# Stick-breaking attention: the low part of every third unit formed by TensorE and copied by ScalarE, the second output sum on GpSimd

## The diff under test

For every third unit (n % 3 == 2, 13 of 40) VectorE's subtraction is left out. PE transposes into a bank that it leaves open, later adds minus identity times the high part to it, and ScalarE copies the rest to `split` as the low part. PE does this matmul in the step in which it also does that unit's value products, which wait for ScalarE's copy. ScalarE makes the negated identity once, after the two table copies at the start of the stage, and PE waits for it ahead of its loop. The second output sum of each head goes from VectorE to GpSimd, two steps later.

```diff
-    KEEP, SCAN, MUL, TURN, HIGH, LOW, VALUES, Y_LOW = 1, 2, 3, 4, 5, 5, 6, 7
+    KEEP, SCAN, MUL, TURN, HIGH, LOW, MINUS, VALUES, Y_LOW, Y_SUM = 1, 2, 3, 4, 5, 5, 6, 7, 8, 9
...
+    BY_PE = [n for n in range(N) if n % T_BANKS == T_BANKS - 1]
+    BY_DVE = [n for n in range(N) if n not in BY_PE]
...
+        def wait_for_low(eng, n):
+
+            if n in BY_PE:
+                eng.wait_ge(low_copied, BY_PE.index(n) + 1)
+            else:
+                eng.wait_ge(low_made, BY_DVE.index(n) + 1)
...
+            nc.scalar.activation(minus_one[:, :], R["ident"][:, :], ACT.Copy, scale=-1.0).then_inc(minus_made, 1)
...
+                n = k - MINUS
+                if n in BY_PE:
+                    act.wait_ge(rest_made, BY_PE.index(n) + 1)
+                    nc.scalar.activation(split[:, n % SPLIT_RING, :, 1, :], ps_t[:, n % T_BANKS, :, :], ACT.Copy).then_inc(low_copied, 1)
...
                 n = k - LOW
-                if 0 <= n < N:
+                if n in BY_DVE:
...
                     dve.wait_ge(y_low_made, h + 1)
+                    at_least(dve, y_made, h)
                     nc.vector.tensor_tensor(y_sum[:, :, :, :], ps_y[0:HD, h % 2, :, :, :], y_low[:, :, :, :], ALU.add).then_inc(y_sum_made, 1)
-                    dve.wait_ge(y_sum_made, h + 1)
-                    to = R["y"][(h % 2) * HD:(h % 2 + 1) * HD, h // 2, :].rearrange("p (a b) -> p a b", a=2)
-                    nc.vector.tensor_tensor(to, y_sum[:, :, 0, :], y_sum[:, :, 1, :], ALU.add).then_inc(y_made, 1)
...
-            for k in range(MUL, N + MUL):
+            for k in range(MUL, N + Y_SUM + 1):
+                h = last_of_head(k, Y_SUM)
+                if h is not None:
+                    pool.wait_ge(y_sum_made, h + 1)
+                    pool.wait_ge(w_made, min(k - MUL, N))
+                    to = R["y"][(h % 2) * HD:(h % 2 + 1) * HD, h // 2, :].rearrange("p (a b) -> p a b", a=2)
+                    nc.gpsimd.tensor_tensor(to, y_sum[:, :, 0, :], y_sum[:, :, 1, :], ALU.add).then_inc(y_made, 1)
+                    pool.wait_ge(y_made, h + 1)
...
-                at_least(pe, low_made, n - T_BANKS + 1)
+                if n >= T_BANKS:
+                    wait_for_low(pe, n - T_BANKS)
                 for b in range(4):
-                    mm = pe.transpose(ps_t[:, n % T_BANKS, b, :], w[:, n % W_RING, b * P:(b + 1) * P], R["ident"][:, :])
+                    mm = pe.matmul(ps_t[:, n % T_BANKS, b, :], w[:, n % W_RING, b * P:(b + 1) * P], R["ident"][:, :], start=b == 0, stop=n in BY_DVE and b == 3, is_transpose=True, skip_group_check=True)
                 mm.then_inc(turned, 1)
+
+            def take_high(n):
+
+                pe.wait_ge(high_made, n + 1)
+                pe.matmul(ps_t[:, n % T_BANKS, :, :], minus_one[:, :], split[:, n % SPLIT_RING, :, 0, :], start=False, stop=True, skip_group_check=True).then_inc(rest_made, 1)
 
             def values(n):
                 h, kind = UNITS[n]
-                pe.wait_ge(low_made, n + 1)
+                wait_for_low(pe, n)
...
             pe.wait_ge(mask_made, 1)
+            pe.wait_ge(minus_made, 1)
             for k in range(N + VALUES):
...
                 if 0 <= n < N:
                     turn(n)
+                n = k - MINUS
+                if n in BY_PE:
+                    take_high(n)
                 n = k - VALUES
                 if 0 <= n < N:
                     values(n)
```

More of the change, by code:

```diff
@@ L1032, in phase_stick_breaking @@
         zeros = s.sb("zeros", [P, TG], F32R)
+        minus_one = s.sb("minus_one", [P, P], F32R)
         chunks = keep[3 * ROPE:P, :, :].rearrange("p a b -> p (a b)")
@@ L1043, in phase_stick_breaking @@
         mask_loaded, mask_made, zeros_made, ones_made = (s.sem(n) for n in ("mask_loaded", "mask_made", "zeros_made", "ones_made"))
-        half_made = s.sem("half_made")
+        half_made, minus_made = s.sem("half_made"), s.sem("minus_made")
+        rest_made, low_copied = s.sem("rest_made"), s.sem("low_copied")
         z_done, keep_made, sig_made, left_made, edge_made = (s.sem(n) for n in ("z_done", "keep_made", "sig_made", "left_made", "edge_made"))
```

## The program it belongs to

```python
z = einsum('bqhd,bkhd->bhqk', q, k) * SB_HEAD_DIM ** -0.5
log_keep  = where(strict, log_sigmoid(-z), 0.0)
log_later = cumsum(log_keep, axis=3, reverse=True) - log_keep
w = where(strict, exp(log_sigmoid(z) + log_later), 0.0)
y = einsum('bhqk,bkhd->bqhd', w, v)
```

## Where the time went without the edit

| what | value |
|---|---|
| median of 3 runs | 909.37 us (908.03 to 911.36) |
| profiled execution, its own time | 907.44 us |
| span of the slowest core in it | 905.9 us (cores 891.0 to 905.9) |
| PE busy over the span | 730.0 us, 81% |
| VectorE (DVE) busy | 536.2 us, 59% |
| ScalarE (ACT) busy | 394.1 us, 44% |
| GpSimd (POOL) busy | 314.4 us, 35% |
| mean granted TensorE clock of that core | 0.931 |

### Its profile

The page is one execution under the profiler, slowest core; times in us unless marked ns, Lnnn a source line. Parts: engine busy times, 40 slices in busy tenths (PEclk is TensorE's granted clock), DMA queues, the critical chain, the costliest instruction groups (busy, mean ns, idle before and its releaser), DMA issues. The chain is left out here.

```text
span 905.9 us, 13506 instructions; the slowest of 8 cores (891.0 to 905.9 us)
## 1 busy us (share of the span) xinstructions
PE 730.0 (81%) x4082; PEld 621.7 (69%) x4082; DVE 536.2 (59%) x810; ACT 394.1 (44%) x660; POOL 314.4 (35%) x214
## 2 busy tenths in 40 slices
PE   0478589999999999585487876999683998999992
PEld 0466468887887887485365655888562887999992
DVE  4954585677478374444399994777358254333326
ACT  2544134125124214444377662666533453555540
POOL 0534214014012105412086660232265594444420
PEclk9999889999999999686699997999896999999997
DMA  7955678367457477657699724361198245555501
GB/s 226 341 153 136 198 249 283 116 202 260 137 202 252 130 235 225 208 201 282 204 270 328 274 94 163 116 223 58 61 280 262 94 140 186 188 187 188 183 1 47
DMA packets 89367, 171.75 MB, mean 190 GB/s; under 512 B 4112, under 2 KB 55216, under 8 KB 86128
## 3 DMA queue, kind: packets, MB, share of 16 engines
q1 hardware_dynamic: 89296, 170.88, 58.2%
HBM read 129.71 MB, written 41.16 MB: 189 GB/s over the span
## 5 line engine op out<-in xcount | busy, mean ns | idle before, releaser
L1705 POOL TENSOR_TENSOR f_up_l<-f_up_raw,f_up_h 128x2048 fp32r<-128x2048 f32 x16 | 74.6, 4663 | 88.3 <-ACT f_up_h L1659 88.3
L1781 DVE TENSOR_TENSOR f_a_l<-f_act,f_a_h 128x256 fp32r<-128x256 f32 x32 | 29.7, 931 | 84.1 <-ACT f_a_h L1693 83.9
L105 PE MATMUL f_ps_u<-r_wk,f_up_h 128*128 128x256 f32 x256 | 73.0, 285 | 0.1
L106 PE MATMUL f_ps_u<-r_wk,f_up_l 128*128 128x256 f32 x256 | 72.8, 284 | 0.0
L107 PE MATMUL f_ps_u<-r_wk,f_up_h 128*128 128x256 f32 x256 | 72.8, 284 | 0.0
L1744 DVE TENSOR_TENSOR f_down_l<-r_down_raw,f_down_h 128x2048 fp32r<-128x2048 f32 x18 | 47.3, 2628 | 38.7 <-ACT f_down_h L1664 38.7
L105 PE MATMUL a_ps<-a_h_h,a_wk_h 128*128 128x512 f32 (+1 forms) x160 | 60.2, 376 | 6.3 <-POOL r_hq L710 4.5
L710 POOL TENSOR_TENSOR r_hq<-a_h_f,a_h_h 128x512 fp32r<-128x512 f32 (+1 forms) x32 | 36.3, 1147 | 79.1 <-ACT a_h_h L606 79.1
L710 POOL TENSOR_TENSOR k_lat_l<-a_h_f,k_lat_h 128x512 fp32r<-128x512 f32 (+1 forms) x11 | 12.2, 1133 | 142.7 <-ACT k_lat_h L606 142.7
L105 PE MATMUL a_ps<-k_wv_h,a_h_h 128*128 128x512 f32 (+1 forms) x144 | 57.3, 398 | 4.1 <-POOL k_wv_l L706 4.1
L106 PE MATMUL a_ps<-a_h_h,a_wk_l 128*128 128x512 f32 (+1 forms) x160 | 60.0, 375 | 0.0
(11 more groups left out here) (291 smaller groups left out, 2176.4 us busy)
## 6 DMA issues: line engine op xcount, KB each, us to landing
a_raw<-ada_later SPq DMA_DIRECT2D x32, 512.0 KB, 4.8
k_scratch<-k_keys SPq DMA_DIRECT2D x32, 512.0 KB, 3.9
v_scratch<-k_vals SPq DMA_DIRECT2D x32, 512.0 KB, 4.1
l_vpair<-v_scratch SPq DMA_DIRECT2D x8, 2048.0 KB, 10.0
f_up_raw<-w_up SPq DMA_DIRECT2D x16, 1024.0 KB, 5.5
r_down_raw<-w_down SPq DMA_DIRECT2D x16, 1024.0 KB, 6.0
a_x<-x SPq DMA_DIRECT2D x16, 512.0 KB, 9.0
b_ada<-ada_first SPq DMA_DIRECT2D x8, 1024.0 KB, 16.2
```

Source lines behind the costliest of these rows:

```text
L105: pe.matmul(out, wh, xh, start=first, stop=False)
L106: pe.matmul(out, wl, xh, start=False, stop=False)
L1705: nc.gpsimd.tensor_tensor(up_l[:, i % SLOTS, :, :], up_raw[:, i % SLOTS, :, :], up_h[:, i % SLOTS, :, :].bitcast(F32), ALU.subtract).then_ ...
L1781: nc.vector.tensor_tensor(a_l[:, f % 3, :], act2[:, f % 2, :], a_h[:, f % 3, :].bitcast(F32), ALU.subtract).then_inc(al_made, 1)
```

## On the chip

The edit cost 1.6% of the run time.

The change makes the kernel slower: the ratio to the kernel before is 1.0156 (95% interval 1.0106 to 1.0207), 14.2 us on 910 us. In two of the four executions of the changed kernel (median 928.50 us) one die was disturbed, and the ratio rests on the other two (922.34 and 926.19 us); the profiled execution took 922.34 us.

A forecast was written before the change was run, and what follows sets the result against it. VectorE was taken to set the stick-breaking stage's pace. Subtractions and sums gave -11.8 us, the hand-over +4 and the start +1.6: -6.2 us, all reaching the end, so 903 us, range 896.5 to 909.5.

The forecast's parts named there:

- The moved sum: Stick-breaking stage: eight second sums leave VectorE, 8.1 us of busy time, of which 0.4 us a head, 3.2 us, counts as real.
- Its reading that the sum contends with GpSimd: On VectorE the second sum, 1.011 us, contends with GpSimd in SBUF; moved to GpSimd, it will stretch scans there instead.
- The hand-over PE, ScalarE, PE: On 13 units PE's value products wait for ScalarE's copy in the same step: 0.3 us lost each, 4 us.
- VectorE's load set the pace before: In the stick-breaking stage, 452 to 552 us, VectorE is busy 96.17 of 100 us and sets the pace, 2.4 us a unit.
- the 13 subtractions: Stick-breaking stage: VectorE is relieved of 13 subtractions of 0.659 us each, a gain of 8.6 us.
- the start: Start of the stage: PE waits for the negated identity, so first scores and scan come 1.6 us later.
- The way to a slower kernel that the prediction named (912 us): Stick-breaking stage: PE stands through matmul and copy on 13 units, 12.9 us, and sets the pace, giving 912 us.

## Review

### Why the prediction was wrong

The prediction gave 903 us, a gain of 6 us; measured was a loss of 14.2 us, outside its range.

**The main cause is where the second sum stands in GpSimd's line.** For six of the eight heads it stands ahead of the product of a later head's tile (the sixth unit on). There GpSimd waited 15.7 us in all (up to 4.3 us) for VectorE's first sum, then summed for some 1.5 us, while the scan that the product needs was done. At the place looked at, the product started 6.2 us after its scan. With only the order on GpSimd turned round, product first and then the sum, the ratio fell from 1.0156 to 1.0021: 12.3 of the 14.2 us.

**The moved sum was counted as a gain, and this is the step that failed.** The prediction took it as 0.4 us a head off VectorE, 3.2 us, from busy times alone. Its reading that the sum contends with GpSimd was sound: it took 0.417 us on VectorE at best, of 1.011 us in the mean. Its error was to leave out what GpSimd would wait for. (The sum works on half of the elements of a subtraction in each partition, on a quarter in all.) Moved alone, it cost 3.2 us (ratio 1.0035); within the whole change it cost 15.2 us (with the sum left on VectorE the kernel ran at 0.9989). GpSimd had a third of its time free (busy 66.83 of 100 us), but it takes its instructions in order, and every tile's product lies between the scan and the transposes. A sum that depends on the end of the pipeline (value products, ScalarE's output copy, VectorE's first sum) was put in front of work at its head. This closed a loop, as the code and the waits have it: the product waits for the far end, PE's transposes wait for the product, and the far end for PE. The place alone is not enough for the whole loss, as the 3.2 us show; it takes the later value products and the hand-over of the low part with it.

**The hand-over PE, ScalarE, PE was misread.** The prediction had PE wait for ScalarE's copy within the step and took 0.3 us for each of 13 times, 4 us. The value products come one step later than their matmul, so PE waited 0.8 us for ScalarE's copy in the whole stage of core 6. What the hand-over does cost lies elsewhere. ScalarE's copy waited 10.6 us for the minus matmul, which PE does behind the transposes of a unit two later, so lateness of GpSimd's product reaches ScalarE's next copies sooner. The runs show the interplay, not this path of it: low parts by PE and ScalarE, the later start of 2.35 us included, are worth 4.3 us where the sum stays on VectorE, and cost 7.6 us where it stands ahead of the product on GpSimd (ratio 1.0156 against 1.0072, intervals that do not touch). That the path is this one is argued from the waits; no run took this wait away alone.

**Putting the value products one step later, for all units, was not seen.** Alone it costs 3.3 us (ratio 1.0036).

**VectorE's load set the pace before, and giving it less does help.** The prediction made it -8.6 us for the 13 subtractions, +4 for the hand-over and +1.6 for the start, -3.0 without the sum. Without the sum's move the kernel measured -1.0 us (interval -2.4 to +0.4): the stretch from first scan to last sum fell by 4.2 us, and the start took 2.35. The direction of this part held. The start was mis-sized by 0.75 us: PE's wait for the negated identity stands ahead of two matmuls with zeros that PE did at 445.93 us before, and the prediction counted from the scores at 446.49. The 13 subtractions bought what was counted, once the later value products are set apart: with these alone the stretch was 106.4 us, with the low parts by PE and ScalarE as well 97.9, which is 8.5 us less.

**The way to a slower kernel that the prediction named (912 us) did not happen:** it had PE set the pace, standing through matmul and copy. PE waited 0.8 us for the copy. PE was busy 77.43 of 100 us in the changed stage, as before (77.22).

**A rival that the runs rule out** is the ring of three buffers that hold the high and low parts. ScalarE's copy of the high part waited 21.1 us for value products in the changed kernel, but with four buffers the ratio stayed at 1.0132, and the waits moved to the transposes.

**TensorE's clock was lower in the changed kernel, and was not the main cause.** Over 452 to 552 us the mean granted clock of the eight cores was 0.92 to 0.98 before and 0.87 to 0.91 after. With only the sum moved it was 0.84 to 0.93, at a loss of 3.2 us; with the sum moved and the value products later 0.86 to 0.90, at a loss of 6.6 us; with the whole change and the sum behind the product 0.90 to 0.96, at 1.9 us. So about the same clock goes with losses of 3.2, 6.6 and 14.2 us. How many of the microseconds the lower clock costs was not separated.

### What to carry to other kernels

Before moving work to an engine with idle time, look at what stands behind it in that engine's line, and from which end of the pipeline its input comes: work that waits for the tail must stand behind, not ahead of, the product that feeds the head. A busy share says that there is room and nothing about when. And read the lag constants of a software pipeline in the diff one by one: a step later for one operation is a change of its own, and changes must be tried together as well as alone: here two losses of 3.2 and 3.3 us added up to 6.6, and a third change that gained 4.3 us without the sum's move cost 7.6 us with it.

### What the hardware showed

A small operation on GpSimd takes longer than on VectorE, and beside a scan both stretch. The second sum (64x256) took 0.417 us at best and 0.944 in the median on VectorE, and 0.717 at best and 1.509 in the median on GpSimd. The moved sum starts some 0.2 us after VectorE's first sum, when VectorE has its next scan under way (502.90 against 502.74 us at one place of core 6), and it ended 0.53 us after this scan. The last two sums, with no scan beside them, took 0.72 us, the other six 1.51 to 1.65. The scan of 512 elements took 1.27 us with GpSimd quiet and up to 2.21 us beside it, where the subtraction that reads PSUM kept to 654 to 692 ns. In most places looked at, the one that started second stretched: on core 6 of the changed kernel a scan from 498.39 us took 1.28 us and the product from 498.48 us 2.08 us, in place of 1.09; at 505.91 us the product was first, and the scan from 506.19 us took 1.89. (In the kernel before, two that started within 0.03 us of each other went the other way: scan 2.21 us, product 1.09.) The Trainium skill, "SBUF — State Buffer", section "SBUF: two separate sides", says that VectorE's operations with two SBUF inputs and GpSimd's share one pair of ports, held by one of them for a whole instruction. The trace agrees: operations with two SBUF inputs stretch, and the subtraction does not.

TensorE's clock fell after some single long waits. Core 6 of the changed kernel, stretches around two waits of PE (PE busy first, granted clock in the third column from the end):

```profile
484.00:490.00 6.00, 5.79 (x37) 4.46 (x35) 5.19 (x5) 5.84 (x12) 3.42 (x4) 1.00 0.41 120
490.00:493.00 3.00, 0.01 (x1) 0.04 (x1) 2.90 (x3) 0.96 (x2) 2.70 (x4) 0.95 1.03 310
493.00:496.00 3.00, 3.00 (x11) 2.72 (x12) 0.81 (x1) 1.40 (x3) 3.00 (x3) 0.50 1.05 305
496.00:500.00 4.00, 4.00 (x30) 3.59 (x29) 3.22 (x3) 3.15 (x8) 2.65 (x3) 0.98 0.99 328
500.00:504.00 4.00, 3.75 (x24) 2.87 (x22) 2.63 (x4) 3.95 (x9) 1.67 (x2) 1.00 1.00 382
504.00:507.00 3.00, 0.00 (x0) 0.00 (x0) 2.61 (x4) 1.40 (x3) 2.70 (x4) 0.89 0.74 296
507.00:510.00 3.00, 2.75 (x11) 2.59 (x12) 1.09 (x2) 0.71 (x2) 3.00 (x3) 0.50 0.02 8
```

After PE had stood for 3.19 us and again for 3.50 us, the granted clock was 0.50, that is 1.2 GHz in place of 2.4, just when the late work arrived: the four transposes took 1.09 and 1.08 us there and 0.60 at full clock. In the first case it was back at 0.98 in the stretch from 496 us. Not every such wait did this: on core 1 of the same kernel the four transposes took 1.09 and 1.08 us after waits of 3.19 and 3.52 us, but 0.63 us after waits of 3.01 and, another time, 3.19 us. The Trainium skill, "TensorE: Matmul & The Clock Gate", section "Part 1: The HAM clock gate", has the clock at half rate when the engine has been idle, and the trace agrees with its 0.50.
